# Encoder layer on eight cores: order of the normalisation and projection stages, six convolution taps moved to VectorE, and an earlier load of the search table

**Profile.** One profiled execution on the slowest core, in us unless ns is written; L12 is line 12 of the kernel. 1 busy time (PEld: TensorE's weight loads), 2 busy tenths in 40 slices (PEclk: granted clock), 3 DMA queues, 4 the chain that ended last, 5 costly groups with the idle time before them and its releaser, 6 DMA issues.

```text
span 2072.5 us, 28573 instructions; the slowest of 8 cores (2034.2 to 2072.5 us)
## 1 busy us (share of the span) xinstructions
PE 1513.8 (73%) x10640; PEld 911.2 (44%) x10640; DVE 599.4 (29%) x1546; ACT 681.7 (33%) x960; POOL 150.9 (7%) x181
## 2 busy tenths in 40 slices
PE   3999968788888899715987659658576676685760
PEld 1433423233444445614765446446354454464540
DVE  4524244541112188643221111111111111110017
ACT  5613344468898823301221101101111011011118
POOL 0200000000000000001110101101101001010010
PEclk9777867777888799556998888889788887898785
DMA  8999999999999999499999999999999999999977
GB/s 209 134 113 108 109 109 110 110 110 142 158 128 108 110 141 173 180 226 198 210 232 199 191 206 203 200 197 204 221 193 201 213 200 200 196 204 212 185 144 293
DMA packets 62918, 361.60 MB, mean 174 GB/s; under 512 B 7616, under 2 KB 9024, under 8 KB 49472
## 3 DMA queue, kind: packets, MB, share of 16 engines
q0 software_dynamic: 40624, 232.07, 77.6%
q1 hardware_dynamic: 22160, 127.70, 19.4%
HBM read 528.90 MB, written 113.25 MB: 310 GB/s over the span
## 4 chain that ended last, share of the span: by engine, by line
PE 58%; another core or an unknown queue 13%; ACT 11%; DVE 8%; issue 7%; DMA 3%; DVEq 0%; ACTq 0%; SPq 0%; POOL 0%; POOLq 0%
PE ps L654 12%; PE ps L656 12%; PE ps L670 11%; ACT ptb L807 6%; PE ps L449 5%; PE ps L537 3%; PE ps L550 2%; PE ps L475 2%; DMA xt<-x 1%; PE ps L425 1%; PE ps L427 1%; PE ps L499 1%; DVE zt L1123 1%; ACT jq L873 1%
## 5 line engine op out<-in xcount | busy, mean ns | idle before, releaser
L654 PE MATMUL ps<-xgT,wch 128*128 128x256 bf16 x2048 | 296.3, 293 | 212.9 <-DMA wch<-w_exp 210.9
L853 ACT ACTIVATE sa<-ps 128x256 f32<-128x256 f32 x256 | 98.1, 383 | 853.4 <-PE ps L656 853.4
L1224 DVE TENSOR_TENSOR actT<-ps,sa 128x256 bf16<-128x256 f32 x256 | 108.7, 425 | 835.0 <-ACT sa L853 832.6
L654 PEld LDWEIGHTS ps<-xgT,wch 128*128 128x128 bf16 x2048 | 211.0, 104 | 303.0 <-issue 231.1
L670 PE MATMUL ps<-wch,actT 128*128 128x512 bf16 x1024 | 273.3, 394 | 55.7 <-DMA wch<-w_exp 55.7
L656 PE MATMUL ps<-xgT,wch 128*128 128x256 bf16 x2048 | 290.3, 289 | 0.0
L807 ACT ACTIVATE ptb<-ps 128x1536 bf16<-128x1536 f32 x171 | 241.8, 1447 | 34.5 <-PE ps L537 32.3
L656 PEld LDWEIGHTS ps<-xgT,wch 128*128 128x128 bf16 x2048 | 212.9, 104 | 36.5
L537 PE MATMUL ps<-qT,kT 96*128 96x512 bf16 x512 | 166.5, 442 | 5.5 <-issue 4.5
L670 PEld LDWEIGHTS ps<-wch,actT 128*128 128x128 bf16 x1024 | 101.6, 101 | 137.1 <-issue 70.6
L550 PEld LDWEIGHTS ps<-vaug,ptb 128*128 128x128 bf16 x2048 | 82.5, 103 | 130.6 <-issue 130.1
(11 more groups left out here) (205 smaller groups left out, 1456.6 us busy)
## 6 DMA issues: line engine op xcount, KB each, us to landing
wch<-w_exp POOLq DMA_DIRECT2D x40, 2048.0 KB, 71.9
w_early<-w_exp POOLq DMA_DIRECT2D x24, 3072.0 KB, 212.6
wch<-w_early SPq DMA_DIRECT2D x24, 3072.0 KB, 23.8
wch<-w_exp POOLq DMA_DIRECT2D x40, 1024.0 KB, 81.5
xt<-x SPq DMA_DIRECT2D x16, 512.0 KB, 8.3
xe<-x SPq DMA_DIRECT2D x16, 512.0 KB, 70.3
moe_acc<-r SPq DMA_DIRECT2D x16, 512.0 KB, 7.8
rt<-moe_acc SPq DMA_DIRECT2D x16, 512.0 KB, 12.4
```

The lines of the kernel that those rows point to most:

```text
L654: pe.matmul(gb[:, 0:CAP], lhsT=T.wgate(sl, k, j), rhs=T.xgT[e_ % 2][:, k, :], start=(k == 0), stop=(k == 7))
L853: act.activation(out=T.sa[ft % 2][:], in_=bank(4 + ft % 2)[:, 0:CAP], func=AF.Silu).then_inc(s["m_sa"], 1)
L1224: dve.tensor_tensor(out=T.actT[ft % 4][:], in0=bank(4 + ft % 2)[:, CAP:2 * CAP], in1=T.sa[ft % 2][:], op=ALU.mult).then_inc(s["m_act"], 1)
```

**Starting point.**

| | before |
|---|---|
| time, median of 3 runs | 2068.15 us (2065.85 to 2070.8) |
| profiled execution, its own time | 2073.89 us |
| its span, slowest core | 2072.5 us (cores 2034.2 to 2072.5) |
| PE, DVE, ACT busy | 1513.8, 599.4, 681.7 us |
| first matmul of the gated input / last of its results | 43.05 / 121.2 us |
| convolution begins / stage 2 begins | 121.4 / 285.3 us |
| DVE busy from 125 to 275 us | 54.3 us |
| granted TensorE clock, 125 to 175 us | 0.81 |
| last router matmul of stage 5 ends | about 875 us |
| table in, search begins / first expert matmul | 894.0 / 964.6 us |
| DMA share, 880 to 960 us | 0.97 to 1.03 |

**Task.**

```python
def conformer_conv(u, conv_w, conv_b, conv_ln_g, conv_ln_b):
    a, g = u[..., :CONV_CHANNELS], u[..., CONV_CHANNELS:]
    h = a * jax.nn.sigmoid(g)
    h = lax.conv_general_dilated(h, conv_w[:, None, :], (1,), 'SAME',
        dimension_numbers=('NWC', 'WIO', 'NWC'), feature_group_count=CONV_CHANNELS)  # depthwise, width 31
    return jax.nn.silu(layer_norm(h + conv_b, conv_ln_g, conv_ln_b))

def reference(x, ...):                       # x 8 x 2048 x 1024
    h = layer_norm(x, emb_ln_g, emb_ln_b)
    proj = einsum('bsd,df->bsf', h, w_in)
    attn_out = mla_attention(...)            # 8 heads, 512 columns of output
    conv_out = conformer_conv(...)           # 512 channels
    mix = einsum('bsf,fd->bsd', concatenate([attn_out, conv_out], -1), w_o)
    h = layer_norm(ALPHA * h + mix, ln1_g, ln1_b)
    affinity = softmax(h @ w_router)         # 16 experts
    gates, idx = top_k(affinity.T, 256)      # each expert picks 256 tokens
    moe = scatter(idx, gates * ((silu(xg @ w_gate) * (xg @ w_up)) @ w_down))   # w: 16 x 1024 x 2048, float32
    return layer_norm(ALPHA * h + moe, ln2_g, ln2_b)
```

**Patch.** Six things, in the order of the program. (1) Stage 1's three programs are no longer one loop over tiles with a fixed lag: the norm of the tiles, the turned columns and the gated pieces are interleaved in a written order, in which the gated pieces of a block start before the next block is turned. The loads of x from tile 8 on are issued after the convolution's input weights have arrived. (2) TensorE does 25 of the 31 taps; VectorE does the other six into a float32 tile, each tap reading the sum of the one before. (3) VectorE, not ScalarE, empties the PSUM bank of a piece, adding bias and its own six taps; ScalarE squares from there. The channel norm comes one iteration later. (4) In stage 5 the turning of a tile follows its projection after two iterations, not four, the router after three, not five; the two last steps of the norm are in one iteration. (5) The projection's bias row is loaded as one row, not as 128 equal ones. (6) The two constants of stage 6 are loaded before stage 5, not after it.

```diff
 pe_program
-    turn(0)
-    turn(1)
     pe.wait_ge(s["ld_wc"], 16)
-    gated(0)
-    for b in range(1, 4):
+    for b in range(4):
+        gated(b, (0, 1, 2))
         if b + 1 < 4:
             turn(b + 1)
-        gated(b)
+        gated(b, (3,))
...
             if i >= 2:
-                pe.wait_ge(s["b_ysq"], i - 1)
-            for k in range(31):
+                pe.wait_ge(s["b_y"], i - 1)
+            for k in range(NTP):          # 25
...
-    for it in range(NT + 5):
+    for it in range(NT + 3):
-        t = it - 4
+        t = it - 2                        # turn r1
-        t = it - 5
+        t = it - 3                        # router
 act_program
+    normed(0, 4)
+    columns_of_h(0)
+    normed(4, 10)
+    gate_in(0, 2)
+    normed(10, 12)
+    columns_of_h(1)
+    gate_in(2, 4)
...
-            act.wait_ge(s["b_conv"], i + 1)
-            act.activation(out=T.yc[b % 2][:, m, :], in_=bank(i % 2), func=AF.Identity, bias=T.cb[:, m:m + 1], scale=1.0)
+            act.wait_ge(s["b_y"], i + 1)
-            act.activation(out=T.ysq[i % 3][:], in_=bank(i % 2), func=AF.Square, bias=T.cb[:, m:m + 1], scale=1.0).then_inc(s["b_ysq"], 1)
+            act.activation(out=T.ysq[i % 3][:], in_=T.yc[b % 2][:, m, :], func=AF.Square).then_inc(s["b_ysq"], 1)
 dve_program
+    def own_taps(i):
+        b, m = SEQ[i]
+        dve.wait_ge(s["b_h"], 16)
+        if i >= 2:
+            dve.wait_ge(s["b_y"], i - 1)
+        for k in range(NTP, 31):
+            n = (31 - NTP) * i + k - NTP
+            src = T.hcp[:, m, b * 512 + k:b * 512 + k + 512]
+            w = T.cw[:, m * 31 + k:m * 31 + k + 1]
+            if k == NTP:
+                dve.tensor_scalar(out=T.tap[i % 2][:], in0=src, scalar1=w, scalar2=None, op0=ALU.mult).then_inc(s["b_tap"], 1)
+            else:
+                dve.wait_ge(s["b_tap"], n)
+                dve.scalar_tensor_tensor(out=T.tap[i % 2][:], in0=src, scalar=w, in1=T.tap[i % 2][:], op0=ALU.mult, op1=ALU.add).then_inc(s["b_tap"], 1)
-    for i in range(18):
+    own_taps(0)
+    for i in range(19):
+        if i + 1 < 16:
+            own_taps(i + 1)
+        if i < 16:
+            dve.wait_ge(s["b_conv"], i + 1)
+            dve.wait_ge(s["b_tap"], (31 - NTP) * (i + 1))
...
+            dve.scalar_tensor_tensor(out=T.yc[b % 2][:, m, :], in0=bank(i % 2), scalar=T.cb[:, m:m + 1], in1=T.tap[i % 2][:], op0=ALU.add, op1=ALU.add).then_inc(s["b_y"], 1)
+        j = i - 1                         # ysum, qsum of piece j
...
-        if i >= 5 and (i - 5) % 4 == 0:
-            channel_norm((i - 5) // 4)
+        if i >= 6 and (i - 6) % 4 == 0:
+            channel_norm((i - 6) // 4)
 sp_program
     for t in range(NR, NT):
+        if t == 8:
+            sp.wait_ge(s["ld_wc"], 16)
...
-    sp.dma_start(out=T.b0e[:], in_=X.b0).then_inc(s["ld_e"], 16)
+    sp.dma_start(out=T.b0e[:], in_=X.b0[0:1, :]).then_inc(s["ld_e"], 16)
...
+    sp.dma_start(out=T.tp[:].rearrange("p t c -> p (t c)"), in_=X.tp).then_inc(s["ld_tk"], 16)
+    sp.dma_start(out=T.gmat[:], in_=X.gmat).then_inc(s["ld_tk"], 16)
     stage_end(sp, s, 3)
...
     stage_end(sp, s, 5)
-    sp.dma_start(out=T.tp[:].rearrange("p t c -> p (t c)"), in_=X.tp).then_inc(s["ld_tk"], 16)
-    sp.dma_start(out=T.gmat[:], in_=X.gmat).then_inc(s["ld_tk"], 16)
```

More of the change, by code:

```diff
@@ L39 @@
 NRS = 8
+NTP = 25
 class Arena:
@@ L162, in __init__ @@
         self.epsrms = al("epsrms", [128, 1], F32)
+        self.lnA = LnTiles(ar, "lnA", NT)
         self.Wqn = al("Wqn", [128, 3, 8, 64], BF16)
@@ L181, in __init__ @@
         self.invf = al("invf", [128, 1], F32)
-        self.Dg = al("Dg", [128, 4 * 31, 128], BF16)
+        self.Dg = al("Dg", [128, 4 * NTP, 128], BF16)
         self.hcp = al("hcp", [128, 4, S + 30], BF16)
@@ L190, in __init__ @@
         self.hb = [al("hb", [128, D], BF16) for _ in range(NR)]
-        self.lnA = LnTiles(ar, "lnA", NT)
         ar.release(self.wc, *self.xt, *self.hb, self.g0p, self.b0p, *self.lnA.st, *self.lnA.sd, *self.lnA.nm)
@@ L199, in __init__ @@
         self.rti = al("rti", [128, 512], I32)
+        self.tap = [al("tap", [128, 512], F32) for _ in range(2)]
         self.yc = [al("yc", [128, 4, 512], F32) for _ in range(2)]
@@ L209, in __init__ @@
         ar.release(self.wq_f, self.wkv_f, self.qg, self.kvg, self.pos_i, self.ang, self.rt0, *self.rt1, self.rti, self.invf)
-        ar.release(*self.cmean, *self.cm2, *self.crstd, *self.ctmp)
+        ar.release(*self.tap, *self.cmean, *self.cm2, *self.crstd, *self.ctmp)
         ar.flush()
@@ L234, in __init__ @@
         self.wr = al("wr", [128, 8, E], F32)
+        self.tp = al("tp", [128, NT, 2], BF16)
+        self.gmat = al("gmat", [128, 128], F32)
         self.g0e = al("g0e", [128, D], F32)
-        self.b0e = al("b0e", [128, D], F32)
+        self.b0e = al("b0e", [1, D], F32)
         self.g1 = al("g1", [128, D], F32)
@@ L239, in __init__ @@
         self.bhl = al("bhl", [33, D], BF16)
-        self.blf = al("blf", [1, D], F32)
         self.xe = [al("xe", [128, D], F32) for _ in range(NRX)]
@@ L262, in __init__ @@
         self.lnC = LnTiles(ar, "lnC", NR)
-        ar.release(self.attnT, self.convT, self.wo, self.wr, self.g0e, self.b0e, self.g1, self.b1, self.bhl, self.blf, *self.h1b)
+        ar.release(self.attnT, self.convT, self.wo, self.wr, self.g0e, self.b0e, self.g1, self.b1, self.bhl, *self.h1b)
         ar.release(*self.xe, *self.zt, *self.r1, *self.h1T, *self.smx, *self.nsmx, *self.ssum, *self.rsum, *self.sex, *self.lgs, *self.lnA.mv, *self.lnA.rs, *self.lnC.all())
@@ L269, in __init__ @@
         self.ahl = al("ahl", [128, NT * E, 4], BF16)
-        self.tp = al("tp", [128, NT, 2], BF16)
         self.A8 = al("A8", [128, 256], F32)
@@ L273, in __init__ @@
         self.ge = al("ge", [128, 3], F32)
-        self.gmat = al("gmat", [128, 128], F32)
         self.cand = al("cand", [128, 3], F32)
@@ L333 @@
     "a_mv a_rs a_nm a_xn a_xg a_tr a_hT ld_g2 z_o "
-    "ld_wc ld_cb halo b_glu b_sig b_h b_conv b_ysq b_stat b_var b_rs b_sub b_mul b_out b_acc "
+    "ld_wc ld_cb halo b_glu b_sig b_h b_conv b_tap b_y b_ysq b_stat b_var b_rs b_sub b_mul b_out b_acc "
     "ld_wl c_wl c_p c_sq c_ss c_kr c_r c_cn c_t c_kr0 c_fill c_outa c_outd "
@@ L414, in turn, with gated @@
             i_.then_inc(s["a_tr"], 1)
-    def gated(b):
+    def gated(b, ms):
         pe.wait_ge(s["a_hT"], 8 * (b + 1))
-        for m in range(4):
+        for m in ms:
             it = 4 * b + m
@@ L446, in pe_program @@
             if i >= 2:
-                pe.wait_ge(s["b_ysq"], i - 1)
-            for k in range(31):
-                i_ = pe.matmul(bank(i % 2), lhsT=T.Dg[:, m * 31 + k, :], rhs=T.hcp[:, m, b * 512 + k:b * 512 + k + 512], start=(k == 0), stop=(k == 30))
+                pe.wait_ge(s["b_y"], i - 1)
+            for k in range(NTP):
+                i_ = pe.matmul(bank(i % 2), lhsT=T.Dg[:, m * NTP + k, :], rhs=T.hcp[:, m, b * 512 + k:b * 512 + k + 512], start=(k == 0), stop=(k == NTP - 1))
             i_.then_inc(s["b_conv"], 1)
@@ L704, in act_program, with normed @@
     act.wait_ge(s["pool_const"], 4)
[L705 to L709, removed]
+    def normed(t0, t1):
+        rstd(T.lnA, t0, "a_mv", t0 + 1, "a_rs")
+        for t in range(t0, t1):
+            if t + 1 < t1:
+                rstd(T.lnA, t + 1, "a_mv", t + 2, "a_rs")
             act.wait_ge(s["a_nm"], t + 1)
@@ L713, in act_program, with columns_of_h, gate_in @@
             act.activation(out=T.hb[t % NR][:], in_=T.xt[t % NR][:], func=AF.Identity, bias=T.lnA.nm[t][:], scale=T.lnA.rs[t][:]).then_inc(s["a_xn"], 1)
[L714 to L721, removed]
+    def columns_of_h(g):
+        act.wait_ge(s["ld_g0"], 32)
+        act.wait_ge(s["a_tr"], 4 * (g + 1))
+        for k in range(4):
+            act.activation(out=T.hT[:, k, g * 512:(g + 1) * 512], in_=T.turned(k), func=AF.Identity, bias=T.b0p[:, k:k + 1], scale=T.g0p[:, k:k + 1]).then_inc(s["a_hT"], 1)
+    def gate_in(n0, n1):
+        for n in range(n0, n1):
             act.wait_ge(s["b_glu"], n + 1)
@@ L725, in act_program @@
             act.activation(out=T.sig[n % 2][:], in_=bank((n % 2) * 2 + 1), func=AF.Sigmoid).then_inc(s["b_sig"], 1)
+    normed(0, 4)
[5 more added lines that the diff above has]
+    gate_in(2, 4)
+    normed(12, 14)
+    gate_in(4, 6)
+    normed(14, NT)
+    columns_of_h(2)
+    gate_in(6, 10)
+    columns_of_h(3)
+    gate_in(10, 16)
     act.wait_ge(s["ld_cb"], 48)
@@ L741, in act_program @@
             b, m = SEQ[i]
-            act.wait_ge(s["b_conv"], i + 1)
-            if m == 0 and b >= 2:
-                act.wait_ge(s["b_sub"], 4 * (b - 1))
-            act.activation(out=T.yc[b % 2][:, m, :], in_=bank(i % 2), func=AF.Identity, bias=T.cb[:, m:m + 1], scale=1.0)
+            act.wait_ge(s["b_y"], i + 1)
             if i >= 3:
                 act.wait_ge(s["b_acc"], 6 * SEQ[i - 2][0] + 2 * SEQ[i - 2][1])
```

(92 more changed lines are left out.)

**Estimate beforehand.** The prediction took VectorE to become the convolution's bound and the weights to bound the experts. Gains of 0 + 5 + 9 + 4 = 18 us gave 2050 us, 2032 to 2065 in 8 of 10 cases.

**Effect.** Slower: a run takes 1.1% more time than it did.

The changed kernel took 2093.48 us in the median of 4 runs (2089.04 to 2100.13), the kernel before 2069.48 us on the same chip; the ratio is 1.0112, 95% interval 1.0081 to 1.0143. The profiled execution took 2090.35 us, with spans of 2053.4 to 2088.9 us.

The account below looks back on a forecast made before the run.

Parts of the forecast that it names:

- Step 1: Convolution: six taps fewer take 25 us off TensorE, but VectorE becomes the bound, so the gain counts as 0.
- The forecast length: Convolution stage after the change: VectorE's 58 + 74 us of work plus waits and stalls, 158 to 167 us.
- Step 2: First part, gated input: gated matmuls start once the first block is turned, not at 43 us; gain 5 us.
- Step 3: End of the output projection: with the lag two tiles shorter, some 9 us of TensorE's last-tile work go.
- Step 4: Search: its 17.45 us wait for its table goes; 4 us count, the rest becomes longer waits for weights.
- Step 5: Stretch before stage 5's end: time saved there counts in full, as the experts after it are bound by their weights.
- The way named for the other side: Convolution: VectorE's taps wait longer than counted, the stage grows by 25 us, and the time ends at about 2075 us.

**Why the prediction was wrong.**

The prediction was a gain of 18 us, to 2050 us; measured were 2093.48 us against 2069.48, a loss of 24. The main cause of the loss is the convolution on VectorE. With the 31 taps back on TensorE and the rest of the change kept, the kernel took 1.0024 of the time before (0.9984 to 1.0063) where the whole change took 1.0112 (1.0081 to 1.0143), each measured against the kernel before on the same chip. The convolution, from its first matmul to the start of the next stage, grew from 149.4 to 184.2 us in the mean of the cores.

**Step 1, the convolution was counted at 0 us.** This is the step that failed, in two ways. The forecast length, 158 to 167 us, added to VectorE's work (132 us forecast, 136.6 measured on core 0) 10 us for waits between dependent taps and 16 to 25 us for stalls on ScalarE. These were not too small: measured were 9.3 and 13.2 us of such waits, besides some 5 us in small gaps. What the sum had at nothing is VectorE's wait for TensorE, 20.0 us: 16.2 before it can empty a bank and 3.8 for a block sum. TensorE in turn stood 64.6 us before the block sums, waiting for VectorE. The two now take turns, and a sum over one engine cannot show that. With only four taps on VectorE it had 23.6 us less work, but the stage became just 12.4 us shorter, and its wait for TensorE before emptying a bank rose to 30.2 us. That the turns set the length is read from these traces; no run with another place for the block sums tested it. The second way: the 164 us that this was held against were those of core 3, where from 125 to 175 us the granted clock was 0.81 with TensorE busy without a break. Six of the eight cores were granted the full clock in that stretch and took about 145 us for the stage, and so lost 39 us where core 3 lost 20.

**Step 2, the new order of the first part was to gain 5 us.** It lost 8 us. The gated matmuls (those that make the convolution's input) began at 30.4 us instead of 42.8, but ended at 119.9 instead of 111.5. The forecast saw the early start and the stall to be removed, and not the waits that the new order puts between pieces: on core 0 TensorE waited 18.9 us for a gate product instead of 7.7, and 9.1 us for weights that it had not waited for before. With the old order back in the changed kernel the matmuls ended at 109.9 us and the ratio was 1.0067 (1.0044 to 1.0089). Whether the clock had a part is open: from 25 to 50 us it was granted at 0.54 to 1.00 on the cores before and at 0.66 to 0.88 after.

**Step 3, a shorter lag in the output projection was to take 9 us off its tail.** The forecast took the time per tile as given and counted the tail alone. With the old lags back in the changed kernel the stage took 141.2 us instead of 151.3: the shorter distance closes a loop from VectorE through ScalarE's copies, the router and the next projection that takes 8.4 us a tile. The weight stream then began at 870.6 instead of 879.9 us.

**Step 4, the search's wait of 17.45 us for its table was to go, and 4 us of it to count.** The wait went, and 0 us of it counted. It belonged to core 3 alone; on the other seven the same table landed 1.8 to 3.2 us after its issue. And even core 3 did not pay for it at the experts: from the start of the weight stream to its first expert matmul it took 88.1 us, the seven others 84.6 to 88.0. On those seven, and on all eight after the change, TensorE waited another 15 to 19 us after the search, for the rows of the first expert's tokens. In the chain of core 0 of the kernel before this gather stands as

```profile
917.68 25.20 DMA xg<-h_rows,idxi
```

and core 3, which came last out of the search, waited for none of it. In the mean both kernels take 86.6 and 86.4 us for that stretch.

**Step 5, "what lies ahead of stage 5's end counts in full".** This failed as well, and hid much of the loss. Stage 5 is the output projection with its norm and the router. In the kernel before, six of the eight cores reached it early and waited in it 36 to 44 us for their stores, beside the transfers that convert weights: with six of the 24 conversions left out, its last router matmul began at 810 us in the mean, with all of them at 855 us. After the change there was no such wait on any core. So the 43 us lost in stage 1 and the 10 lost in the projection were partly paid out of that wait, and 19.3 us arrived at the weight stream, from which the rest of the time is the experts' transfers: 1127 us before, 1123 us after.

The way named for the other side, a convolution that grows by 25 us, was the one that came. It grew by 35, the time was 2093.48 us and not 2075, and a chance of 0.05 for a slower kernel was too little.

**What to carry to other kernels.**

Before a sum is made from the slowest core, look at where the same stage lies on the others. Work taken off TensorE looks cheap on a core whose TensorE has a lower granted clock (20 us lost there, 39 on the others), and a wait that the slowest core alone shows may bring nothing. Work moved from the bound engine to an in-order engine that also empties its banks has to be counted as a loop of both, with the order of each engine's program, and so does a shorter lag in a software pipeline. A gain or a loss ahead of a stage that waits for background transfers counts only beyond that wait, so find first how early the stage could end if those transfers were all that it waited for.

**What the hardware showed that was not expected.**

In the same code, from 125 to 175 us of the kernel before, cores 2 and 3 had a granted clock of 0.81 with TensorE busy in every microsecond, and the other six, two of them on the same die, 1.00; cores 3 and 0:

```profile
125.00:175.00 50.00, 50.00 (x187) 20.61 (x186) 14.42 (x34) 7.30 (x12) 0.00 (x0) 0.81 1.01 112
```

```profile
125.00:175.00 50.00, 49.78 (x225) 22.42 (x228) 24.34 (x50) 15.12 (x21) 0.00 (x0) 1.00 1.01 112
```

The convolution's matmuls took 141.5 us on the one and 119.8 us on the other from first to last start. With six taps moved the stage took 183.9 to 184.4 us on all eight cores; but there all eight had a mean granted clock of 0.77 or 0.78 in it, so this says nothing of what a lower clock costs. The run with the moved taps but both old orders does, since its cores differed; cores 4 and 7:

```profile
125.00:175.00 50.00, 37.44 (x131) 15.01 (x130) 41.53 (x74) 3.15 (x5) 0.00 (x0) 0.73 1.01 114
```

```profile
125.00:175.00 50.00, 32.18 (x124) 13.33 (x123) 40.10 (x73) 3.16 (x5) 0.00 (x0) 0.80 1.01 112
```

The four cores at 0.73 (cores 2 to 5) took 188.3 to 190.5 us for the stage, the four at 0.80 to 0.83 took 183.2 to 185.0 us. So the stage was some 5 us longer at the lower clock, where with all taps on TensorE the two cores at 0.81 took 18 us more than the others.
